# A mixer's order of work on VectorE and ScalarE: low parts ahead of waits, row sums behind the fifth key unit, buffers chosen by when they come free

### What does this kernel compute?

```python
xn = rms_norm(h, g_mix_pre)
q, k, v, o, gi, gf, u = split(xn @ w_in)            # 2048 x (4*1024 + 16 + 1024)
q, k = split(silu(causal_depthwise_conv(concat(q, k), w_qk_conv)))
log_i, log_f = gi + b, log_sigmoid(gf + b)
cell = rms_norm(mlstm(q, k, v, log_i, log_f), g_mlstm)
h_ml = sigmoid(o) * cell
h_pool = multiscale_pool(u, w_pool, pool_scale)     # windows 2, 4, 8, 16
h = h + rms_norm(concat(h_ml, h_pool) @ w_out, g_mix_post)
h = h + rms_norm(square(relu(rms_norm(h) @ w_ff1)) @ w_ff2, g_ff_post)
h = h + rms_norm((p @ w_ple) * sigmoid(rms_norm(h) @ w_ple_gate), g_ple_post)
```

### What does the change do?

- **Row sums.** `stat()` moves from behind `k0` unit 5 and three o units to directly behind `k0` unit 4; the o0 units are spread two by two over `k0` 4 to 7 instead of 3, 3, 2 over 5 to 7. In the opening loop ScalarE and VectorE split six units instead of four.
- **Order on VectorE and ScalarE.** Most `after(...)` calls become `lows(...)`, which makes the same high or low parts and does not wait for the unit itself. The gates' low part, formerly ahead of the row sums' use, goes between two groups of `window_rows`; the gate chain gets the low parts of three units ahead of it; `k_conv(3)` and `k_silu(3)` move behind the exponential arguments; `weights_high/low(0)` move from ahead of the pool units to behind them.
- **Order on TensorE.** The gate sums (`gsel`) move from behind `k0` 7 to behind `k1` 0. At the mixer's end: `own_turn("u1")` ahead of `pool_unit(0)`, `scores(1, .)` ahead of the eight `outp` units.
- **Buffers.** `window_rows` gets its own place (`xw`) instead of lying in `kf`; so the upper half of `kf` serves as two more buffers, `raw_e`, for units up to `k1` 5. `low_at` says when a low part will be made, and `ring` chooses buffers by it.

```diff
-K0_OWN = {5: [("o0", 0), ("o0", 1), ("o0", 2)], 6: [("o0", 3), ("o0", 4), ("o0", 5)], 7: [("o0", 6), ("o0", 7)]}
+K0_OWN = {_i: [("o0", 2 * _i - 8), ("o0", 2 * _i - 7)] for _i in range(4, 8)}
...
+E_LAST = UNIT["k1", 5]
+LOW_AT = {("pool", 0): UNIT["u1", 3] + 3, ("pool", 1): UNIT["u1", 3] + 3, ("x", 0): UNIT["outp", 0] + 3}
+LOW_AT.update({("x", _i): UNIT["x", _i - 1] + 2 for _i in range(1, 8)})
+def low_at(u):
+    n = SPLIT_UNITS.index(u)
+    return LOW_AT.get(UNIT_ORDER[u], SPLIT_UNITS[n - WS] + 3 if n >= WS else 1)
...
-        if split(u):
-            n = SPLIT_UNITS.index(u)
-            free[slot] = SPLIT_UNITS[n - WS] + 2 if n >= WS else 1
-        else:
-            free[slot] = u + 1
+        free[slot] = low_at(u) if split(u) else u + 1
...
+        raw_e = kf[:, NT:H, :].rearrange("p (s two) t -> p s (two t)", two=2)
...
                 elif kind == 1:
+                    sp.wait_ge(xo_ready, 1)
+                    sp.wait_ge(sq_ready, KT // 4)
+                    sp.wait_ge(xl_ready, KT // 2)
...
                 window_unit("k0", i)
-                if i == 7:
-
-                    pe.wait_ge(gate_sb, 1)
-                    pe.matmul(psB[0:H, S:2 * S], gsel[:, 0, :], gsb[:, :], start=True, stop=True)
-                    pe.matmul(psB[0:H, 0:S], gsel[:, 1, :], gsb[:, :], start=True, stop=True).then_inc(gate_f, 1)
+                if i == 4:
+                    stat()
                 for name, j in K0_OWN.get(i, ()):
                     own_unit(name, j)
-                if i == 5:
-                    stat()
...
+            own_turn("u1")
             pool_unit(0)
-            own_turn("u1")
             pool_unit(1)
+            scores(1, 0)
+            scores(1, 1)
             for j in range(OUTP_MID):
                 outp(j)
-            scores(1, 0)
-            scores(1, 1)
...
+            def lows(name, j):
+                upto(splits_at(UNIT[name, j]))
...
-                upto(min(j + 1, WS))
+                upto(min(j + 1, 6))
...
             for i in range(8):
-                upto(splits_at(UNIT["x", i]))
+                upto(min(SPLIT_UNITS.index(UNIT["x", i]) + 2, len(SPLIT_UNITS)))
...
-            after("k0", 5)
+            lows("k0", 4)
             window_rows(0)
+            lows("k0", 5)
             window_rows(1)
-            after("k0", 6)
+            lows("k0", 6)
             window_rows(2)
-            after("gates", 0)
+            lows("gates", 0)
+            window_rows(3)
+            dve.wait_ge(unit_done, GATES + 1)
             dve.tensor_tensor(gsb[:, :], psB[0:4 * H, 2 * S:3 * S], row[0:4 * H, :], ALU.mult).then_inc(gate_sb, 1)
-            window_rows(3)
```

More of the change, by code:

```diff
@@ L215, in build @@
         kf = sb("kf", [P, H, S], F32, heads)
+        rows = ExitStack()
+        with rows:
+            xw = sb("xw", [P, 3, KT, NO], F32, rows)
         dw = sb("dw", [P, TT, H, T], F32, heads)
@@ L307, in raw_of @@
             s = RAW_RING[u][0]
-            for tile, count in zip((raw, raw_g, raw_k, raw_n, raw_x, raw_p), KINDS):
+            for tile, count in zip((raw, raw_e, raw_g, raw_k, raw_n, raw_x, raw_p), KINDS):
                 if s < count:
@@ L639, in _ @@
                     own_turn("o0")
+                    pe.wait_ge(gate_sb, 1)
+                    pe.matmul(psB[0:H, S:2 * S], gsel[:, 0, :], gsb[:, :], start=True, stop=True)
+                    pe.matmul(psB[0:H, 0:S], gsel[:, 1, :], gsb[:, :], start=True, stop=True).then_inc(gate_f, 1)
                 elif i == 3:
@@ L937, in _ @@
             pooled_high(1)
-            after("pool", 0)
             k_silu(7)
-            after("pool", 1)
+            lows("pool", 0)
+            weights_high(0)
+            lows("outp", 0)
+            weights_high(1)
             act.preload_act_table_set("sigmoid_and_others")
@@ L1283, in _ @@
             weigh(1, 1)
+            weights_low(0)
+            lows("outp", 0)
             weights_low(1)
```

97 lines of the change are left out of this document (51 added, 46 removed).

### What did one profiled run look like?

The page is one execution under the profiler, slowest core; times in us unless marked ns, Lnnn a source line. Parts: engine busy times, 40 slices in busy tenths (PEclk is TensorE's granted clock), DMA queues, the critical chain, the costliest instruction groups (busy, mean ns, idle before and its releaser), DMA issues.

```text
span 812.6 us, 7555 instructions; the slowest of 8 cores (801.0 to 812.6 us)
## 1 busy us (share of the span) xinstructions
PE 655.2 (81%) x3150; PEld 324.5 (40%) x3150; DVE 210.9 (26%) x322; ACT 124.0 (15%) x177; POOL 5.9 (1%) x13
## 2 busy tenths in 40 slices
PE   7799759999573599999987777677777777778986
PEld 7575446677442478654321212112111111113623
DVE  5916973534633251114000000000000000001313
ACT  5710322431330220112000000000000000000211
POOL 0100000000000000000000000000000000000000
PEclk9989779999776699999999999999999999999999
DMA  8732636556532999999999999999999999999993
GB/s 249 255 104 91 240 109 207 181 188 254 178 132 95 317 341 328 300 339 320 345 324 341 332 324 345 320 346 319 349 311 351 323 338 338 329 338 329 338 325 114
DMA packets 64801, 223.65 MB, mean 275 GB/s; under 512 B 9208, under 2 KB 9464, under 8 KB 64768
## 3 DMA queue, kind: packets, MB, share of 16 engines
q1 hardware_dynamic: 64768, 223.17, 82.5%
HBM read 222.62 MB, written 0.52 MB: 275 GB/s over the span
## 4 chain that ended last, share of the span: by engine, by line
DMA 48%; PE 39%; DVE 8%; issue 2%; ACT 1%; SPq 1%; DVEq 0%; ACTq 0%
DMA raw<-stream 24%; PE psB L576 10%; DMA raw_g<-stream 7%; DMA raw_w<-stream 5%; DMA raw_p<-stream 5%; PE psA L432 4%; PE psA L433 4%; PE psA L434 4%; PE psA L576 3%; DMA raw_n<-stream 2%; DMA raw_k<-stream 2%; PE psA L591 2%; PE psA L489 2%; DVE wl L1043 2%; PE psA L597 1%
## 5 line engine op out<-in xcount | busy, mean ns | idle before, releaser
L1362 DVE SCALAR_TENSOR_TENSOR qf<-psA,rowp 128x256 f32<-128x256 f32 x16 | 6.8, 424 | 324.8 <-PE psA L591 324.8
L432 PE MATMUL psA<-xx,wh 128*128 128x512 f32 x128 | 54.2, 424 | 15.4 <-DVE wl L1043 15.4
L994 ACT ACTIVATE hs<-psA 128x512 f32<-128x512 f32 x16 | 9.6, 598 | 334.3 <-PE psA L576 334.3
L1043 DVE TENSOR_TENSOR wl<-raw,wh 128x1024 fp32r<-128x1024 f32 x35 | 42.1, 1221 | 50.8 <-ACT wh L832 50.5
L433 PE MATMUL psA<-xx,wh 128*128 128x512 f32 x128 | 52.8, 412 | 0.0
L434 PE MATMUL psA<-xx,wl 128*128 128x512 f32 x128 | 52.4, 409 | 0.0
L832 ACT ACTIVATE wh<-raw 128x1024 fp32r<-128x1024 f32 x35 | 36.2, 1052 | 69.9 <-DMA raw<-stream 42.9
L432 PE MATMUL psA<-ph,wh 128*128 128x512 f32 x64 | 27.9, 436 | 22.9 <-ACT yt L952 15.2
L576 PE MATMUL psB<-raw_w,qf 128*64 128x512 f32 x116 | 30.4, 613 | 8.9 <-DMA raw_w<-stream 8.5
L432 PEld LDWEIGHTS psA<-xx,wh 128*128 128x128 f32 x128 | 25.4, 199 | 27.4 <-DVE wl L1043 18.7
L576 PE MATMUL psA<-raw,zf 128*64 128x512 f32 x88 | 23.4, 613 | 10.8 <-DMA raw<-stream 10.7
(11 more groups left out here) (269 smaller groups left out, 870.9 us busy)
## 6 DMA issues: line engine op xcount, KB each, us to landing
raw<-stream SPq DMA_DIRECT2D x126, 512.0 KB, 13.5
raw_x<-stream SPq DMA_DIRECT2D x70, 512.0 KB, 18.5
raw_w<-stream SPq DMA_DIRECT2D x57, 512.0 KB, 18.6
raw_p<-stream SPq DMA_DIRECT2D x42, 512.0 KB, 18.8
raw_g<-stream SPq DMA_DIRECT2D x35, 512.0 KB, 18.8
raw_k<-stream SPq DMA_DIRECT2D x32, 512.0 KB, 18.6
raw_n<-stream SPq DMA_DIRECT2D x24, 512.0 KB, 18.8
scratch<-stream SPq DMA_DIRECT2D x14, 512.0 KB, 18.9
```

What stands on the lines that cost most here:

```text
L432: pe.matmul(out, a[0], b[0], start=first, stop=False)
L994: act.activation(hs[:, c % 2, :], psA[:, S * (c % 2):S * (c % 2 + 1)], ACT.Copy).then_inc(hs_ready, 1)
L1043: dve.tensor_tensor(lo_of(u), raw_of(u), hi_of(u).bitcast(F32), ALU.subtract).then_inc(low_ready, 1)
L1362: link(dve.scalar_tensor_tensor(out=r, in0=hidden_tile(c), scalar=0.0, in1=over_tiles(rowp[:, 1, :], NT), op0=ALU.max, op1=ALU.mult))
```

### How long did it take before?

| | us |
|---|---|
| median of three runs | 813.49 |
| the profiled execution's own time | 814.31 |
| its span, slowest core (core 0) | 812.6 |
| spans of the eight cores | 801.0 to 812.6 |
| PE busy | 655.2 (81%) |
| DVE busy | 210.9 (26%) |
| ACT busy | 124.0 (15%) |
| DMA moved | 223.65 MB, 275 GB/s over the span |

### What happened to the run time?

New time over old: 0.942, so faster.

The changed kernel takes **768.7 us** (median of four runs, 766.6 to 794.8) beside 815.0 for the kernel before on the same chip (four runs, 813.2 to 816.6). The ratio is 0.942, with a 95% interval of 0.939 to 0.946. Forecast were 765 us and a range of 752 to 790.

A forecast was written before the change was run, and what follows sets the result against it. A loop of low part, load and split was taken as the bound before 328 us, not an engine. Terms summed to -51.4 us, span 761.2; 3 us added and 1.7 around the span gave 765.9, forecast 765, range 752 to 790.

The forecast's parts named there:

- last x unit + 484.6: Whole span: the end comes 484.6 us after the last x unit, so moving that unit shortens the span equally.
- Opening: Up to the first k1 unit: fifth low part and row sums come earlier, k1 0 at 76.8 instead of 92.8, -16.0 us.
- k1 0 to k1 4: Key stage: third low part now ahead of the gate chain, k1 4 ends at 130.1 instead of 154.6, -8.5 us.
- k1 5 to q1 7: TensorE busy 42.90 of 42.9 us before; no change but a start 24.5 us earlier, q1 7 done at 173.0.
- To the token stage: From q1 7 to x 0: pool 1 in its own buffer, x 0 at 214.3 instead of 250.1, -11.3 us.
- The 3 us that I added for slow clock: Added to the 761.2 us span for uncounted exchanges and slow clock behind the two remaining waits.
- Token stage: x units: 15.2 us wait and 4.1 slow clock go, 3.7 pause in x 1 comes; 62.3 instead of 77.9, -15.6 us.
- The clock: Matmuls up to the last x unit: the skill's 13/16 clock rule would cost 58 us; the trace disagrees.
- lost rhythm: Rival, k1 stage: ScalarE blocks in high parts, two to four stalls of 7 us; 785 to 803 us, chance 0.10.
- hold once per x unit: Rival, token stage: TensorE held 2 to 3 us per x unit, 782 us; chance 0.10 together with late sums.
- DMA lead: Rival: the stream was up to 5 units behind before and is not now; 8 us more gain, 757 us, chance 0.07.
- The slower case: Rival: k1 and x steps wait for loads into late low parts' buffers, 9.8 us each; 843 us at eight, chance 0.03.

The follow-up runs named there:

- the sixth experiment: Changed kernel without the two `raw_e` buffers, ring rule and orders as changed: 773.7 us, ratio 0.947.
- the last one: Changed kernel with `lows` waiting again for TensorE's units, for key units and gates on ScalarE and VectorE: 769.5 us, ratio 0.940.
- the second profile: Changed kernel run again with no edit, profiled on all eight cores as base for the other runs: 773.5 us, ratio 0.945.
- the fourth experiment: Changed kernel plus 36 idle 128-column products in TensorE's hole ahead of the turn of `u1`: 772.4 us, ratio 0.943.
- the second experiment: Changed kernel plus 32 idle 128-column products on TensorE behind the fifth x unit: 779.8 us, ratio 0.952.
- the first profile: Profiled execution of the changed kernel with no further edit, in which one die's cores had a lower clock: 794.8 us.
- the one with the other late order: Changed kernel with `k_conv` and `q_rows` ahead of the pool units' low parts on VectorE, and ScalarE's silu earlier: 765.2 us, ratio 0.935.

### Why was the prediction right, and where it was not?

**What bounds the kernel: right.** A loop of low part, load and split, and not an engine at its limit. TensorE's waits for low parts stay away even with the old seven buffers (the sixth experiment) and with the units waited for again (the last one), and they stay away with the old ring rule too; with the new ring alone on the kernel before, 16.8 to 21.0 us of them are there on every core. By elimination the order of the low parts is what broke the loop in the key stages. No run puts that order back by itself, so this step is argued and not shown.

**The rule "last x unit + 484.6": right, with one condition.** It gave 481.7 to 491.0 us on all cores of all profiles but six cores of one kernel. My argument for it (nothing in flight ahead of TensorE at 328 us) left out the release of the queue at x 1's low part, 550 to 555 us ahead of the end with the old ring and 555 before. Had the change moved the first event without the second, my sum would have come out up to 14 us too early (498.8 against 484.6).

**Opening: too large, and wrong parts.** k1 0 at 76.8 forecast, 75.2 on core 5 and up to 81.5 on others. I worked from core 0 of the kernel before (92.8), one of the later ones (86.3 to 93.4). On the average of cores the gain is 11.7 us and not 16.0. I put all of it on the fifth low part and the sums' place. With the old opening in the changed kernel k1 0 is at 77.5 to 82.9, so most of the gain comes by the other way too. The wait of 3.0 us before the statistics is 1.3 on core 5 and 1.6 to 4.5 in the second profile.

**k1 0 to k1 4: right.** 53.3 forecast, 52.5 on core 5, with no wait for a low part. **k1 5 to q1 7:** 42.9 forecast, 44.6 (clock 0.96 instead of 1.00). On the average of cores k1 0 to `q1` 7 gains 11.4 us, where I had 8.5.

**To the token stage: the chain right, two terms of it under-sized.** Forecast after `q1` 7, and measured on core 5: both low parts +13.1, +12.8; `q_rows` +16.7, +16.2; exchange +17.9, +17.5; `k_conv` +20.7, +20.3; turn starts +21.9, +21.5; pool done +30.1, +30.1. Then the scores, 3.8 forecast from the earlier trace rows, took 6.9, and eight outp units 8.6 instead of 7.4. x 0 came at 217.9 instead of 214.3. On the average of cores this stage gains 6.0 us where I had 11.3, the largest miss. This is the timeline row of the scores in the changed kernel, to hold against the third of the earlier trace rows:

```profile
202.35 7.07 PE L566 MATMUL psA<-qf,kf 128*128 128x64 f32 x32
```

The row of 3.79 us stood behind the outp units, and the change moves the step behind the pool. I took over its duration and not the clock of its new place. The trace of before has that clock too: its pool ran at 0.50, as the windows of that stretch on core 0 show.

```profile
217.70:226.00 8.30, 7.25 (x33) 7.12 (x34) 6.47 (x13) 1.71 (x4) 0.00 (x0) 0.50 0.99 304
238.60:242.50 3.90, 3.82 (x34) 3.65 (x32) 0.73 (x2) 0.91 (x2) 0.00 (x0) 1.00 0.00 0
```

The first is the pool, the second the scores. The 3 us that I added for slow clock were meant for a pause's after-effect. On the two cores of the fourth experiment whose hole was filled that effect is about 3 us indeed. But the pool's 7.2 us in my sum came from a pool that already ran at 0.50, so turn and pool, 8.2 us forecast, took 8.6; what the low clock cost beyond the sum stood in the scores (3.1) and the outp units (1.2).

**Token stage: a pause that isn't there.** The description ahead of the prediction says that VectorE's part of this stage still makes three low parts ahead of its first copy, and the 3.7 us pause in x 1 rests on that. It is an error of mine in reading the change. Its last hunk gives VectorE the rule that ScalarE has:

```diff
             for i in range(8):
-                after("x", i)
+                upto(min(SPLIT_UNITS.index(UNIT["x", i]) + 2, len(SPLIT_UNITS)))
+                dve.wait_ge(unit_done, UNIT["x", i] + 1)
```

so low part and copy alternate. VectorE's timeline on core 5 shows it:

```profile
218.69 1.21 DVE L1061 TENSOR_TENSOR wl<-raw_x,wh 128x1024 fp32r<-128x1024 f32 x1
223.85 0.75 DVE L1323 TENSOR_SCALAR yt<-psA,par 128x512 f32<-128x512 f32 x1 [3.94 <-PE psA L449]
224.51 1.22 DVE L1061 TENSOR_TENSOR wl<-raw_x,wh 128x1024 fp32r<-128x1024 f32 x1
```

VectorE waits there for TensorE, not the other way. The stage took 58.6 us and not 62.3. This miss of +3.7 and the one before it of -3.6 cancelled: the last x unit ended at 276.5 where I had 276.6. The close total is in that part luck. On the average of cores the four terms -16.0, -8.5, -11.3 and -15.6 measured -11.7, -11.4, -6.0 and -16.7, with misses of both signs: -51.4 forecast, -45.8 measured.

**The sum.** 484.9 us of rest on core 5, span 761.4 where I had 761.2 before the added 3 us. That agreement flatters: my sum starts from the slowest core of before, and core 5 is not the slowest. The spans in the second profile are 760.2 to 771.0, and the median is 3.7 us above the forecast.

**The clock.** From 217.9 to 276.5 and from 357 to 741 us core 5 runs at a granted 1.00, the level of 2.4 GHz, and in the second profile all eight cores average 0.973 to 0.980 over the span. The rule that the prediction quoted, a die taken to 13/16 once three of its cores run dense matmuls (the Trainium skill, "TensorE: Matmul & The Clock Gate", section "Seeing it yourself"), would make the 58.6 us of the token stage 72, an estimate from that page's figure; the trace disagrees for these cores. It agrees on the die with the lower clock in the first profile, as core 3 shows:

```profile
280.00:357.00 77.00, 77.00 (x447) 50.05 (x446) 11.11 (x16) 9.92 (x16) 0.00 (x0) 0.81 0.79 262
```

Cores 0 and 1 of the kernel with the old ring rule have 0.81 in the token stage too. So my blunt "the trace disagrees" in the prediction held for the trace that I had, and doesn't hold everywhere.

**The rivals.** No lost rhythm: TensorE has no wait for a low part between 75 and 173 us on any core. No hold once per x unit: the token stage is solid. No DMA lead: shown by the second experiment. The slower case, loads into buffers of late low parts, was a real mechanism with the wrong sign of the edit: it is what the old ring rule does, and what the new one undoes.

### What carries over to other kernels?

Where one queue loads everything in order and a written order frees the buffers, add up the waits of the queue and of the engine that eats its data, and look for the event behind which a full stream starts; the end is that event plus a constant, and its time, not busy shares, is what a change moves. There can be two such events, and a change has to move both. Parts of one change that repair the same slip don't add: here the opening was worth 10 to 11 us alone and 3 to 5 with the rest, so undo parts from the changed kernel as well as adding them to the old one. And when a step is moved, take its duration from a row at the clock of its new neighbours.

### What did the runs show of the hardware that I had not expected?

- **A clock that falls while TensorE works.** On core 1 of the kernel whose hole was filled, TensorE's granted clock was 1.00 in 184 to 194 us, 0.89 in 194 to 199 and 0.50 in 199 to 206, while TensorE was busy for 9.25 of 10, 3.44 of 5 and 6.95 of 7 us. A wait of 1.4 us stands there between the pool and the scores. On core 2 of that kernel the fall comes inside the pool, whose products follow each other without a gap: a pair takes 0.22 us up to 193.7 us and 0.43 from 194.0 on. The last wait, of 1.1 us, had ended at 192.1. Its windows have the granted clock, 0.81 and then 0.50:

```profile
192.00:195.00 3.00, 2.86 (x21) 2.86 (x21) 1.96 (x4) 0.99 (x3) 0.00 (x0) 0.81 1.00 321
195.00:199.15 4.15, 4.15 (x22) 4.15 (x21) 2.74 (x5) 1.27 (x3) 0.00 (x0) 0.50 1.00 341
```

Whether it is the short waits, the idle products in the hole or the pool's small ones that bring the fall I did not isolate.
- **Cores differ by up to 9 us by the end of `q1` 7** (170.6 to 179.3 in one profile), with the same program and the same bytes. Part of it is the wait in the opening for the sixth unit's load, 1.6 to 4.5 us in the second profile. The cores mostly keep the difference to the end: in that profile and in the one with the other late order the core that ends `q1` 7 last also ends last.
